# Layer 0's first norm ahead of the modulation, and half-channel products while the last modulation chunk loads

**Profiler page.** The page is one execution under the profiler, slowest core; times in us unless marked ns, Lnnn a source line. Parts: engine busy times, 40 slices in busy tenths (PEclk is TensorE's granted clock), DMA queues, the critical chain, the costliest instruction groups (busy, mean ns, idle before and its releaser), DMA issues.

```text
span 2836.5 us, 38394 instructions
## 1 busy us (share of the span) xinstructions
PE 2538.7 (90%) x15744; PEld 1414.5 (50%) x15744; DVE 836.1 (29%) x1977; ACT 595.7 (21%) x1176; POOL 170.2 (6%) x178
## 2 busy tenths in 40 slices
PE   6999988999998899899899599988999798888875
PEld 3466557744445544344344356757788533333333
DVE  1254454421114431111111624454411521111114
ACT  3343232120002011111111044333120111111111
POOL 0000000000000111111111000000000011111110
PEclk8999989999997899999999899989999799999997
DMA  7011023422102489999998531112331699999993
GB/s 299 23 60 38 30 79 132 151 90 89 59 0 105 179 342 422 419 393 410 369 406 340 246 143 60 67 56 96 116 154 60 246 380 425 424 418 415 414 399 152
DMA packets 74558, 617.36 MB, mean 218 GB/s; under 512 B 17678, under 2 KB 17678, under 8 KB 32016
## 3 DMA queue, kind: packets, MB, share of 16 engines
q1 hardware_dynamic: 50192, 564.52, 48.8%
q0 software_dynamic: 24192, 50.39, 4.7%
HBM read 604.87 MB, written 47.71 MB: 230 GB/s over the span
## 4 chain that ended last, share of the span: by engine, by line
PE 84%; DVE 6%; issue 4%; DMA 3%; ACT 2%; SPq 0%; POOLq 0%; DVEq 0%; ACTq 0%; POOL 0%
PE bank L1787 22%; PE bank L1802 10%; PE bank L1272 9%; PE bank L296 6%; PE bank L1287 3%; PE bank L1277 3%; PE bank L1777 3%; PE bank L374 3%; PE bank L981 1%; PE bank L996 1%; PE bank L444 1%; PE bank L426 1%; DVE arena L2026 1%; PE bank L313 1%; DMA arena<-expert_rows 1%
## 5 line engine op out<-in xcount | busy, mean ns | idle before, releaser
L1787 PE MATMUL bank<-ring,arena 128*64 128x512 f32 (+1 forms) x1648 | 590.5, 627 | 99.6 <-issue 94.9
L1787 PEld LDWEIGHTS bank<-ring,arena 128*64 128x64 f32 (+1 forms) x1648 | 204.2, 157 | 424.5 <-issue 423.5
L1787 PE MATMUL bank<-branches,arena 128*64 128x512 f32 (+1 forms) x528 | 262.3, 655 | 0.0
L1272 PE MATMUL bank<-normed,ring 128*128 128x512 f32 (+1 forms) x768 | 255.5, 486 | 0.0
L1965 DVE TENSOR_TENSOR arena<-bank,arena 128x256 f32<-128x256 f32 x83 | 35.3, 425 | 706.5 <-ACT arena L1889 706.5
L1711 POOL DMA_INDIRECT arena<-hidden_rows,block_slots x81 | 82.3, 1016 | 2226.5 <-DVE block_slots L1539 1618.1
L1272 PEld LDWEIGHTS bank<-normed,ring 128*128 128x128 f32 x768 | 145.9, 190 | 101.8 <-issue 91.8
L1889 ACT ACTIVATE arena<-bank 128x256 f32<-128x256 f32 x83 | 31.9, 385 | 688.6 <-PE bank L1787 688.6
L296 PE MATMUL bank<-normed,ring 128*128 128x512 f32 (+1 forms) x448 | 173.9, 548 | 0.0
L1802 PE MATMUL bank<-ring,arena 128*64 128x512 f32 (+1 forms) x560 | 163.4, 597 | 1.3 <-DVE arena L1971 1.3
L1802 PE MATMUL bank<-arena 128*64 128x512 f32 (+1 forms) x528 | 140.0, 604 | 1.1 <-ACT arena L1892 1.1
(11 more groups left out here) (432 smaller groups left out, 3474.3 us busy)
## 6 DMA issues: line engine op xcount, KB each, us to landing
ring<-in_wexp SPq DMA_DIRECT2D x96, 2048.0 KB, 19.6
ring<-in_wst SPq DMA_DIRECT2D x54, 2048.0 KB, 8.5
branches<-in_wexp SPq DMA_DIRECT2D x34, 2048.0 KB, 21.3
ring<-in_wexp SPq DMA_DIRECT2D x66, 1024.0 KB, 21.2
arena<-in_wexp SPq DMA_DIRECT2D x64, 1024.0 KB, 22.3
arena<-expert_rows SPq DMA_DIRECT2D x9, 2048.0 KB, 9.9
ring<-in_wst SPq DMA_DIRECT2D x4, 1536.0 KB, 11.4
branches<-expert_rows SPq DMA_DIRECT2D x3, 2048.0 KB, 16.2
```

Of the source, the lines that this page charges most:

```text
L1272: last = nc.tensor.matmul(ps[2 * (n % 4)][:, c0:], wg[:, k, i * P:(i + 1) * P], H[:, k, c0:], start=(k == 0), stop=(k == KD - 1))
L1787: last = nc.tensor.matmul(ps[2 + s][r0:r1, :], XT_[:, s, k * P + r0:k * P + r1], wt[:, k, :], start=(k == 0), stop=(k == KD - 1))
```

**Old kernel.**

| | us |
|---|---|
| median of 3 runs | 2838.22 |
| lowest and highest | 2836.29, 2838.88 |
| span of the profiled execution, first to last instruction | 2836.5 |
| mean granted TensorE clock of that execution | 0.939 |
| TensorE matmul busy | 2538.7 (90%) |
| VectorE busy | 836.1 (29%) |
| ScalarE busy | 595.7 (21%) |
| chain that ended last, by engine | PE 84%, DVE 6%, issue 4%, DMA 3%, ACT 2% |

**Computes.**

```python
for l in range(DEPTH):
    mod_x = jnp.split((silu(c) @ w_mod[l] + b_mod[l])[:, None, :], 6, axis=-1)
    mod_c = jnp.split((silu(c_ctx)[None, :] @ w_mod[l] + b_mod[l])[:, None, :], 6, axis=-1)
    hx = modulate(rmsnorm(x, g_mix[l]), mod_x[0], mod_x[1])      # h * (1 + scale) + shift
    hc = modulate(rmsnorm(ctx, g_mix[l]), mod_c[0], mod_c[1])
    y_x, y_c = hybrid_mixer(hx, hc, ...)     # first product: h @ w_in[:, :672], the latents
    x = x + mod_x[2] * y_x
    ...                                      # second norm and modulation, routed experts
return rmsnorm(x, g_final)
```

**Patch.** The constants are reordered so that those that the start needs come first and are loaded alone; the rest of them, and the two small arrays, are issued behind the fifth chunk. The chunks of the start come in the order modulation 0, 2, 1, the first latent chunk, modulation 3; the first latent chunk takes the slot of modulation chunk 0. The norm of layer 0 (squares, sum, root, multiply) stands ahead of the modulation products on all three engines. The modulation is turned and applied in two halves of four channel tiles: the first half needs chunks 0 and 2, the second 1 and 3. Four latent products run over channel tiles 0 to 3 as soon as the first half is modulated, keep their four open sums in banks 0 to 3, and run over tiles 4 to 7 later. The modulation rows take banks 4 and 5 and their columns banks 6 and 7 instead of banks 0 to 4. Layer 1 is as before.

```diff
...
 MOD_AT = [[v[n * len(v) // 4:(n + 1) * len(v) // 4] for n in range(4)] for v in _late]
-ORDER_OF_USE = [[(l, j) for j in range(0 if l == 0 else MOD_FIRST, N_CH) if not MOD_FIRST <= j < N_MOD_CH] for l in range(L)]
+FIRST_MODS = (0, 2, 1, 3)
+ORDER_OF_USE = [[(l, j) for j in range(CH_MLA, N_CH)] for l in range(L)]
 for _l in range(L):
...
     ORDER_OF_USE[_l][_at:_at] = _late[_l]
+ORDER_OF_USE[0][:1] = [(0, 0), (0, 2), (0, 1), (0, CH_MLA), (0, 3)]
 ALL_CHUNKS = sum(ORDER_OF_USE, [])
...
 _at = 0
-for _name, _n in (("ident", 128), ("ones", 128), ("bd", 128), ("mlmask", 256), ("rwmask", 256), ("lev", 384),
-                  ("reset", 512), ("cs", 512), ("sel", 1024), ("dup", 64), ("eye", 64), ("tri", 64), ("eps", 2), ("cond", 16),
-                  ("g_final", 8), ("before", 128), ("count", 128), ("pin", 64 * L), ("j", 1), ("pin_of", L), ("rank_of", L), ("table", 4 * L), ("choice", TT * TOPK),
-                  ("b_mod", 48 * L), ("g_norm", 16 * L)):
+for _name, _n in (("ident", 128), ("ones", 128), ("dup", 64), ("eps", 2), ("cond", 16), ("b_mod", 48 * L), ("g_norm", 16 * L), ("bd", 128), ("mlmask", 256), ("rwmask", 256), ("lev", 384),
+                  ("reset", 512), ("cs", 512), ("sel", 1024), ("eye", 64), ("tri", 64),
+                  ("g_final", 8), ("before", 128), ("count", 128), ("pin", 64 * L), ("j", 1), ("pin_of", L), ("rank_of", L), ("table", 4 * L), ("choice", TT * TOPK)):
     CN[_name] = _at
     _at += _n
-CN_N = _at
+CN_N, CN_FIRST = _at, CN["bd"]
...
-        consts_in, x_moved = sem("consts_in"), sem("x_in_and_out")
+        consts_in, rest_in, x_moved = sem("consts_in"), sem("rest_of_consts_in"), sem("x_in_and_out")
         smalls_in = sem("smalls_in")
...
         norm = {n: sem(f"norm_{n}") for n in NORM}
+        first_mod = sem("first_mod")
...
-        def norm_act_modulate(act, l, w, c0):
+        def norm_act_modulate(act, l, w, c0, ks=(0, KD)):
             v, shift = (0, 0) if w == "mix" else (1, 24)
-            for k in range(KD):
+            for k in range(*ks):
                 act.wait_ge(norm["n"], nth(w, l) * NORM["n"] + k + 1)
+                if w == "mix" and l == 0:
+                    act.wait_ge(first_mod, k // 4 + 1)
                 for half in range(2):
...
             last.then_inc(mod_turned, 1)
+
+        FIRST_ROW, FIRST_TURN = {0: 4, 2: 5, 1: 4, 3: 5}, {0: 6, 2: 6, 1: 7, 3: 7}
+
+        def first_mod_dve(dve, ch, half):
+
+            at = slice(4 * half, 4 * half + 4)
+            dve.wait_ge(mod_turned, 2 * half + 2)
+            for i, j in ((2 * half, half), (2 * half + 1, 2 + half)):
+                ch.add(nc.vector.tensor_tensor(MOD[:, 4 * j:4 * j + 4, :], ps[FIRST_TURN[j]][:, 8 * i:8 * i + 8].rearrange("p (m c) -> p m c", c=2),
+                                               bcast(cn("b_mod", 4, 4 * j), 2, 2), ALU.add))
+            ch.settle()
+            nc.vector.scalar_tensor_tensor(AMX[:, 0, at, :], MOD[:, KD + 4 * half:KD + 4 * half + 4, :], 1.0,
+                                           bcast(cn("g_norm", 4, 4 * half), 2, 2), ALU.add, ALU.mult).then_inc(first_mod, 1)
...
-            def latent(j):
+            def latent(j, k0=0, k1=KD):
                 n = CH_MLA + j // 4
-                if j % 4 == 0:
+                if j % 4 == 0 and k0 == 0:
                     wait_chunk(pe, l, n)
...
                 c0 = q0 if j < 3 else 0
-                for k in range(KD):
+                for k in range(k0, k1):
                     if j == 0:
...
                     last = nc.tensor.matmul(ps[j][:, c0:], w[:, k, (j % 4) * P:(j % 4 + 1) * P], H[:, k, c0:], start=(k == 0), stop=(k == KD - 1))
-                last.then_inc(mla["z"], 1)
+                if k1 == KD:
+                    last.then_inc(mla["z"], 1)
+
+            def first_rows(j):
+                if j in (1, 3):
+                    pe.wait_ge(mod_row, j // 2 + 1)
+                for k in range(KD):
+                    mod_rows(pe, 0, j, k, FIRST_ROW[j])
+
+            def first_turn(j):
+                mod_turn(pe, 0, j, FIRST_MODS.index(j), MROW[j], FIRST_TURN[j])
...
+            if l == 0:
+                pe.wait_ge(cond_ready, 2)
+                first_rows(0)
+                first_rows(2)
+                first_turn(0)
+                first_turn(2)
+                first_rows(1)
+                first_turn(1)
+                latent(0, 0, 4)
+                latent(1, 0, 4)
+                first_rows(3)
+                latent(2, 0, 4)
+                first_turn(3)
+                latent(3, 0, 4)
             for j in range(4):
-                latent(j)
+                latent(j, 4 if l == 0 else 0)
             mean_square(0, 0, 3)
...
         def _(sp):
-            sp.dma_start(CT[:, :], consts).then_inc(consts_in, 16)
+            sp.dma_start(CT[:, 0:CN_FIRST], consts[:, 0:CN_FIRST]).then_inc(consts_in, 16)
             sp.dma_start(XS[:, :, :], xin.rearrange("(t p) d -> p t d", p=P)).then_inc(x_moved, 16)
...
                     sp.wait_ge(sh["res"], l * SHN["res"])
-                sp.dma_start(S_[:, :], smalls[l, :, :]).then_inc(smalls_in, 16)
-                sp.dma_start(WS[:, :], wsm[l, :, :]).then_inc(smalls_in, 16)
-                for m, j in ORDER_OF_USE[l]:
+                for n, (m, j) in enumerate(ORDER_OF_USE[l]):
+                    if n == (5 if l == 0 else 0):
+                        sp.dma_start(S_[:, :], smalls[l, :, :]).then_inc(smalls_in, 16)
+                        if l == 0:
+                            sp.dma_start(CT[:, CN_FIRST:], consts[:, CN_FIRST:]).then_inc(rest_in, 16)
+                        sp.dma_start(WS[:, :], wsm[l, :, :]).then_inc(smalls_in, 16)
                     wait_released(sp, m, j)
...
             for l in range(L):
-                if l == 0:
-                    pe.wait_ge(cond_ready, 2)
-                    for j in range(MOD_FIRST):
-                        for k in range(KD):
-                            mod_rows(pe, 0, j, k, j)
-                    for j in range(MOD_FIRST):
-                        mod_turn(pe, 0, j, j, MROW[j], 4)
                 norm_pe(pe, l, "mix", 0)
...
                 norm_act_square(act, l, "mix", 0)
+                norm_act_rs(act, ch, l, "mix", 0)
                 if l == 0:
-                    for j in range(MOD_FIRST):
-                        mod_copy(act, 0, j, MROW[j], j)
-                norm_act_rs(act, ch, l, "mix", 0)
-                norm_act_modulate(act, l, "mix", 0)
+                    for j in FIRST_MODS[:3]:
+                        mod_copy(act, 0, j, MROW[j], FIRST_ROW[j])
+                    norm_act_modulate(act, 0, "mix", 0, (0, 4))
+                    mod_copy(act, 0, 3, MROW[3], FIRST_ROW[3])
+                    norm_act_modulate(act, 0, "mix", 0, (4, KD))
+                else:
+                    norm_act_modulate(act, l, "mix", 0)
                 mla_act(act, ch, l)
...
             for l in range(L):
+                norm_dve(dve, l, "mix", 0)
                 if l == 0:
-                    mod_dve(dve, ch, ALL_CHUNKS[:MOD_FIRST], 4)
+                    first_mod_dve(dve, ch, 0)
+                    first_mod_dve(dve, ch, 1)
+                    dve.wait_ge(rest_in, 16)
                 dve.wait_ge(smalls_in, l * 32 + 32)
-                norm_dve(dve, l, "mix", 0)
                 mla_dve(dve, ch, l)
...
```

**After the run.** Run time went down by 0.71%.

Four runs of the changed kernel took 2812.2 to 2825.7 us, median 2819.24; the kernel before, with one more run beside them, 2838.55. The ratio is 0.9929 (95% interval 0.9910 to 0.9947): faster by 0.7%. Over the 21 runs of before and the 8 of the change in this and the next comparison, the means are 2839.0 and 2818.6 us: 20.3 us less.

A forecast was written before the change was run, and what follows sets the result against it. Loads, then TensorE, were taken to bound the start; shorter loads and a nearly always busy TensorE end the latents near 64 to 66 us instead of 90.6. Taking 26 us off gave 2812 us, 2806 to 2822 in 8 cases of 10.

The forecast's parts named there:

- The bound: Start of layer 0: loads hold it until 35.4 us, then TensorE sets the path; 55 us follow the last modulation chunk.
- The terms of the start: Start of layer 0: transposes, norm's sum, rows and turns, latents and waits, with the latents ending near 64 to 66 us.
- the transposes at 9.9 us: Input transposes: loading 1.9 MB of constants later saves about 4.3 us, so they start near 9.9 instead of 14.2 us.
- the norm's sum at 7 us: Norm of layer 0: its sum takes about 7 us instead of 9.9, at 0.43 us per record, to 23 us.
- an end at 64 to 66: Four latent products at the start: they end near 64 to 66 us instead of 90.6.
- Rows and turns: Modulation at the start: four sets of rows, 2 to 3.6 us each, and turns, 1 to 1.7 each, make some 12 us.
- The latents, put at 27.5 us: Four latent products at the start: 27.5 us at full clock, against 30.0 us before.
- Waits for copies and for a late chunk: TensorE at the start: waits for ScalarE's copies and a chunk issued late add 1 to 3 us.
- The uncertain term, the clock: TensorE's clock at the start, 0.50 between 40 and 50 us before: ten microseconds at half clock take back 5.
- the strongest way to no gain: Rows through latents: clock stays at 0.50, latents take 55 us instead of 27.5, time 2838 to 2840 us; same 0.03.
- the 25 to 27 us should reach the end nearly whole; I take 26: Behind the latents: everything waits for them or their slots, so nearly all the start's gain shortens the whole, 26 us.

The follow-up runs named there:

- the next comparison: The changed kernel, unaltered, run again beside the kernel before: median 2817.92 us (4 runs), ratio 0.9921 (0.9891 to 0.9952), 21.8 us between the medians.

**Why the prediction was right.**

The main cause of the measured outcome is the start of layer 0: the first four latent products, for which everything behind them waits, are done at 66 to 67 us instead of 86 to 91 (means of two and three traces: 66.5 and 88.6). The time fell by 20.3 us in the mean of 21 and 8 runs; the 1.8 us by which that differs from 22.1 lie within the scatter of what follows.

- The bound was read rightly. Before, loads held TensorE until 35.4 us, and 55 us of work followed the last modulation chunk although little of it needed that chunk. With the norm moved ahead alone, the rest unchanged, 14.7 us of that work (9.9 of the sum, 4.8 behind it) left the path, the latents ended at 74.1 us and the kernel took 2829.3 us instead of 2839.8. With the constants split alone the last chunk's work began 6.6 us earlier, and it took 2832.0 us.
- The terms of the start came out nearly as summed, with two misses that partly cancel. The forecast had the transposes at 9.9 us, the norm's sum at 7 us to the 23rd microsecond, and an end at 64 to 66; measured were 9.4, 7.1 us to 23.5, and 66.1 (66.9 in a second trace). Rows and turns were summed at 12 us, which of the forecast's own prices (rows 2 to 3.6 us, turns 1 to 1.7) is the lower end only, up to 21 being the upper; they took 10.9, with rows at about 1.9 us. The latents, put at 27.5 us at full clock, took 29.4, because their first 16 records fell into a low clock (8.53 us, 6.9 at full clock). Waits for copies and for a late chunk, put at 1 to 3 us, were 2.3 us of idle TensorE between 30 and 40 us, 1.6 of them just ahead of the first latent product.
- The uncertain term, the clock, went well at the start: it was 1.00 from 20 to 30 us and from 40 to 50, and 0.83 between. A stay at 0.50 through the latents, the strongest way to no gain, did not happen. The half-channel products have a part in that: with them taken back, TensorE was busy 2.67 us between 30 and 40 us, had 0.50 of its clock from 40 to 50, ended the latents at 75.7 us, and the kernel took 2828.3 us, 10.4 more. Of the 9.6 us at the latents' end 3.7 are the clock and 5.9 waiting, in one trace of either kind. The Trainium skill, page "TensorE: Matmul & The Clock Gate", section "What's actually happening", says that this clock follows how busy the engine has lately been; the trace without the half-channel products agrees, with 0.50 behind a stretch of 2.67 us of work in ten. The busy time of a profile does not tell the clock by itself, though: in the kernel before it stood at 0.50 from 40 to 50 us, where the rows have TensorE busy for 10.00 of 10 us.
- The term that was mis-sized is the step "the 25 to 27 us should reach the end nearly whole; I take 26". 19 to 22 us reached it, inside the range but away from its middle. The forecast took one trace of before as the kernel's start; two more show 89.4 and 85.9 us, so the mean gain at the latents' end is 22.1 us and not 24.5. And the stretch behind the latents takes 2745.9 to 2749.2 us in three traces of before and 2749.1 to 2752.3 in two of the change: 2.8 us more in the mean, with 3.3 us between traces of the same code.
- One place of that spread was found, and it belongs to no one kernel: in the scan of the third branch the same products took 57.7, 63.1 and 57.1 us in three executions of the kernel before and 62.7 and 57.2 in two of the changed one. Part of it is the clock (modulation rows there took 3.56 us at 0.87 of the clock over the window in one execution of the changed kernel, 1.90 at 1.00 in the other), part of it waiting: of 5.5 us between the two executions of the changed kernel some 3.0 are the clock and 2.5 waiting of TensorE, of 6.0 between two of the kernel before 5.5 and 0.5. The spread of the whole is not explained by it, nor by the clock as a mean: the three traces of before took 2836.5, 2838.0 and 2835.1 us at mean granted clocks of 0.939, 0.938 and 0.936, so that the shortest has the lowest. The same section of that page of the Trainium skill says that the clock gate looks at activity on a rhythm of its own, which does not start anew with a kernel, so that the place of a change differs from run to run. The traces agree that the place differs from run to run; the rhythm itself no run here shows.
- Open: whether a small fixed part of the 2.8 us is due to the change. Late loads are not a cause that shows: with the constants split alone the stretch was the shortest of all (2742.4 us, though in the shortest of ten runs), and with the norm moved ahead alone, the loads as before, it was the longest (2753.1 us). The number of traces does not tell more.

By the medians the three parts add up to more than the whole: 7.7 us for the constants, 10.5 for the norm, 10.4 for the half-channel products, 28.6 in all against 21.8 for the whole in the same comparison. The intervals of the parts (some 4 and 5 us to either side for the first two) leave this short of shown. A reason would be that each of them fills or shortens the same waiting time; no run separates that. In the changed kernel TensorE has only 1.6 us of waiting for chunks left between its first transpose and the end of the latents.

**What to carry to other kernels.**

At a start that waits for loads, list the work behind the last load and ask of each piece which load it needs: moving a norm ahead, loading constants that are used later behind the first weights, and opening sums over the half that is already there took 22 of 89 us here. Filling a wait of TensorE paid twice here, by the work done and by the clock of what followed: of the 9.6 us that the half-channel products brought at the latents' end, 5.9 were waiting and 3.7 the clock. Before a gain of under 1% is forecast or judged, read the same stretch in more than one trace of the same kernel.

**What the runs showed of the hardware that was not expected.**

The unchanged kernel before took 2830.9 to 2847.1 us in one series of 17 runs, 16 us or 0.6% apart, and its first 90 us varied by 4.7 us between three traces, with the same turns at 6.92, 6.92 and 4.35 us. The low clock came at different places of the same instructions in different executions, and it also stood at 0.50 where the profile has TensorE busy without a break (10.00 of 10 us, from 40 to 50 us in the kernel before). One stretch of the scan in the third branch took 57.1 to 57.7 us in four of eight traces and 62.7 to 65.9 in the other four, with both lengths among the traces of unchanged code.
